# Sparse attention: the order of values, turns and scores alternates between even and odd units

## The diff under test

On TensorE, an even step now runs values, then turns, then scores, and an odd step scores, turns, values; before, every step ran scores, values, turns. The amount of work is the same. The sample's key turns and scorings, before two in one step and none in another, come one in each of steps 1 to 32, right before the prompt's turns. ScalarE copies turned weights before it takes exponentials, and VectorE takes an even step's row maxima after the weights of the next unit. GpSimd's program is not changed.

```diff
--- before.py
+++ after.py
@@ -433,7 +433,7 @@
 
                 return z[:, i // 2, GATE + (i % 2) * SEQ:GATE + (i % 2 + 1) * SEQ]
 
-            KEY_STEPS = {1: [(0, 0), (0, 1)], 2: [(0, 2)], 3: [(0, 3)], 5: [(1, 0), (1, 1)], 6: [(1, 2)], 7: [(1, 3)]}
+            KEY_STEPS = {8 * (b // 2) + 4 * (b % 2) + 1 + q: (b, q) for b in range(NB) for q in range(4)}
             VALUE_STEPS = {49 + 2 * b: b for b in range(NB)}
             PTURN_STEPS = {45: 0, 46: 1, 47: 2}
 
@@ -1254,32 +1254,34 @@
 
                 for n in range(NUNIT):
                     i, j = n // 8, n % 8
-                    if n + 2 < NUNIT:
+                    if n % 2 == 0:
+                        if n >= 3:
+                            values(n - 3)
+                        if j == 6:
+                            cmp_values(i)
+                    elif n + 2 < NUNIT:
                         scores(n + 2)
+                    if n in KEY_STEPS:
+                        sample_keys(*KEY_STEPS[n])
+                    if n == 37:
+                        sample_mask()
+                    if n in PTURN_STEPS:
+                        sample_turn(PTURN_STEPS[n])
+                    if n >= 1:
+                        turn_p(n - 1)
                     if j == 0:
                         cmp_scores(i)
                     if j == 4:
                         turn_cmp(i)
-                    if i < 4:
-                        for b, q in KEY_STEPS.get(j, [])[0:1]:
-                            sample_keys(2 * i + b, q)
-                    if n == 37:
-                        sample_mask()
-                    if n in PTURN_STEPS:
-                        sample_turn(PTURN_STEPS[n])
+                    if j == 2 and i + 1 < HN // 2:
+                        turn_q(i + 1)
                     if n in VALUE_STEPS:
                         sample_values(VALUE_STEPS[n])
-                    if n >= 3:
+                    if n % 2 == 0:
+                        if n + 2 < NUNIT:
+                            scores(n + 2)
+                    elif n >= 3:
                         values(n - 3)
-                    if j == 6:
-                        cmp_values(i)
-                    if n >= 1:
-                        turn_p(n - 1)
-                    if i < 4:
-                        for b, q in KEY_STEPS.get(j, [])[1:2]:
-                            sample_keys(2 * i + b, q)
-                    if j == 2 and i + 1 < HN // 2:
-                        turn_q(i + 1)
                 turn_p(NUNIT - 1)
                 values(NUNIT - 3)
                 sample_fold()
@@ -1551,19 +1553,19 @@
                 exp(1)
                 for n in range(NUNIT):
                     i, j = n // 8, n % 8
+                    if n >= 1:
+                        copy_p(n - 1)
+                    if j == 4:
+                        act.wait_ge(nc_turned, i + 1)
+                        nc.scalar.activation(p_cmpT, ps[:, 7, :], ACT.Copy).then_inc(nc_T, 1)
+                    if j == 2 and i + 1 < HN // 2:
+                        q_copy(i + 1)
                     if n + 2 < NUNIT:
                         exp(n + 2)
                     if j == 1:
                         act.wait_ge(nc_max, i + 1)
                         nc.scalar.activation(p_cmp[:, :, :, 0:NPB], p_cmp[:, :, :, 0:NPB], ACT.Exp).then_inc(nc_exp, 1)
-                    if j == 4:
-                        act.wait_ge(nc_turned, i + 1)
-                        nc.scalar.activation(p_cmpT, ps[:, 7, :], ACT.Copy).then_inc(nc_T, 1)
-                    if n >= 1:
-                        copy_p(n - 1)
-                    if j == 2 and i + 1 < HN // 2:
-                        q_copy(i + 1)
-                    if i < 4 and j in (2, 6) and n < 30:
+                    if i < 4 and j in (3, 7) and n < 30:
                         b = 2 * i + j // 4 + 1
                         load_window("cache_win_k", b, kset[2], sk_turned, 3 * b, sk_loaded[2])
                     if n in (32, 33):
@@ -2092,28 +2094,26 @@
                 gate_weight(0)
                 for n in range(NUNIT):
                     i, j = n // 8, n % 8
-                    if n + 2 < NUNIT:
+                    if n % 2 and n + 2 < NUNIT:
                         row_max(n + 2)
                     if n + 1 < NUNIT:
                         gate_weight(n + 1)
-                    if j == 0:
-                        cmp_max(i)
-                    if i < 4:
-                        for b, q in KEY_STEPS.get(j, [])[0:1]:
-                            sample_keys(2 * i + b, q)
                     if j == 2 and i:
                         mix(i - 1)
+                    if n in KEY_STEPS:
+                        sample_keys(*KEY_STEPS[n])
                     if j == 2:
                         cmp_weights(i)
                     if n in (38, 39, 40):
                         sample_softmax(n - 38)
                     if n in PTURN_STEPS:
                         sample_turn(PTURN_STEPS[n])
+                    if n % 2 == 0 and n + 2 < NUNIT:
+                        row_max(n + 2)
+                    if j == 0:
+                        cmp_max(i)
                     if n in VALUE_STEPS:
                         sample_values(VALUE_STEPS[n])
-                    if i < 4:
-                        for b, q in KEY_STEPS.get(j, [])[1:2]:
-                            sample_keys(2 * i + b, q)
                 mix(HN // 2 - 1)
 
                 dve.wait_ge(n_mix, HN // 2)
```

## What the kernel has to compute

```python
z = _rmsnorm(x, norm_g) @ w_in                     # q, keys and values of three branches, gates
s = einsum('bqghd,bngd->bghqn', qg, cmp_k) * scale # compressed blocks of 32 tokens
p = softmax(where(cmask, s, NEG_INF)) * cmask
o_cmp = einsum('bghqn,bngd->bqghd', p, cmp_v)
...                                                # top 16 blocks of 64 tokens, gathered
ps = softmax(where(smask, einsum('bqghd,bgqkd->bghqk', qg, ksel) * scale, NEG_INF))
o_sel = einsum('bghqk,bgqkd->bqghd', ps, vsel)
pw = softmax(where(wmask, einsum('bqghd,bkgd->bghqk', qg, kw) * scale, NEG_INF))
o_win = einsum('bghqk,bkgd->bqghd', pw, vw)
o = gates[..., 0:1] * o_cmp + gates[..., 1:2] * o_sel + gates[..., 2:3] * o_win
y = x + (o * silu(gate)) @ w_out
```

## Where the time went without the edit

| | before |
|---|---|
| time, median of 3 runs (lowest to highest) | 960.65 us (955.3 to 961.91) |
| span of the profiled execution (its own time is not listed apart from it) | 954.9 us |
| TensorE busy, share of the span | 910.5 us, 95% |
| VectorE, ScalarE, GpSimd busy | 485.2, 292.8, 249.2 us |
| mean granted TensorE clock | 0.986 of full speed |
| 720 to 760 us: TensorE busy, granted clock | 38.63 of 40 us, 1.00 |
| 760 to 800 us: the same | 35.38 of 40 us, 0.96 |
| 800 to 840 us: the same | 34.06 of 40 us, 0.96 |
| 840 to 890 us: the same | 43.55 of 50 us, 1.00 |

### Profiler output for the unedited kernel

The page is one execution under the profiler, slowest core; times in us unless marked ns, Lnnn a source line. Parts: engine busy times, 40 slices in busy tenths (PEclk is TensorE's granted clock), DMA queues, the critical chain, the costliest instruction groups (busy, mean ns, idle before and its releaser), DMA issues.

```text
span 954.9 us, 15899 instructions
## 1 busy us (share of the span) xinstructions
PE 910.5 (95%) x5224; PEld 484.9 (51%) x5224; DVE 485.2 (51%) x965; ACT 292.8 (31%) x716; POOL 249.2 (26%) x353
## 2 busy tenths in 40 slices
PE   8999999999899999999999999999799998888998
PEld 4444444444455543544565676567454444444444
DVE  1148778779445553121224262723677776688311
ACT  6111111113354442032101010423655565655000
POOL 0000223200023340240424242000433446366000
PEclk9999999999899999999999999999799998999999
DMA  9333666593144547782324142130121225032211
GB/s 346 112 130 115 229 230 182 194 294 81 45 134 139 171 154 277 273 209 97 94 84 141 37 138 74 35 91 1 44 68 51 61 74 170 1 89 80 91 45 45
DMA packets 82487, 117.61 MB, mean 123 GB/s; under 512 B 21006, under 2 KB 45790, under 8 KB 82094
## 3 DMA queue, kind: packets, MB, share of 16 engines
q1 hardware_dynamic: 61824, 78.87, 25.1%
q0 software_dynamic: 10944, 29.41, 10.3%
q10 hardware_dynamic: 9648, 8.41, 2.6%
HBM read 108.70 MB, written 11.36 MB: 126 GB/s over the span
## 4 chain that ended last, share of the span: by engine, by line
PE 83%; DVE 5%; DMA 3%; issue 3%; ACT 2%; SPq 1%; POOL 1%; POOLq 1%; ACTq 0%; DVEq 0%
PE ps L732 26%; PE ps L992 11%; PE ps L998 6%; PE ps L1296 6%; PE ps L1015 4%; PE ps L741 4%; PE ps L1054 3%; PE ps L930 3%; PE ps L1166 3%; PE ps L1177 2%; DMA arena<-cache_sb_v 2%; PE ps L908 2%; DVE work L2005 2%; PE ps L880 2%; PE ps L1032 1%
## 5 line engine op out<-in xcount | busy, mean ns | idle before, releaser
L732 PE MATMUL ps<-wring,arena 128*128 128x512 f32 x448 | 195.3, 594 | 1.5 <-issue 1.5
L732 PEld LDWEIGHTS ps<-wring,arena 128*128 128x128 f32 x448 | 84.1, 190 | 104.0 <-issue 103.9
L671 POOL TENSOR_TENSOR z<-z,work 128x1024 f32<-128x1024 f32 (+1 forms) x64 | 80.1, 1254 | 156.3 <-DVE work L2013 155.6
L992 PE MATMUL ps<-wring,z 128*128 128x512 f32 (+2 forms) x320 | 107.1, 490 | 0.0
L1528 ACT ACTIVATE z<-ps,work 128x512 f32<-128x512 f32 (+3 forms) x128 | 66.3, 524 | 73.1 <-DVE work L2005 70.2
L1351 ACT ACTIVATE z<-ps 128x512 f32<-128x512 f32 (+1 forms) x64 | 27.4, 433 | 181.8 <-PE ps L732 147.6
L992 PEld LDWEIGHTS ps<-wring,z 128*128 128x128 f32 x320 | 55.3, 192 | 43.4 <-issue 41.8
L361 POOL DMA_DIRECT2D arena<-cache_sb_k x64 | 34.4, 537 | 161.6 <-DVE work L1648 137.7
L1853 DVE TENSOR_TENSOR arena<-ps,consts 128x512 f32<-128x512 f32 x32 | 30.3, 1020 | 82.3 <-PE ps L1032 82.3
L1810 DVE TENSOR_TENSOR xres<-xres,ps 128x512 f32<-128x512 f32 (+1 forms) x32 | 15.5, 484 | 86.4 <-PE ps L1296 38.9
L2005 DVE TENSOR_REDUCE work<-ps 128x1 f32<-128x512 f32 (+3 forms) x128 | 56.9, 486 | 2.2
(11 more groups left out here) (325 smaller groups left out, 1279.6 us busy)
## 6 DMA issues: line engine op xcount, KB each, us to landing
wring<-w_in SPq DMA_DIRECT2D x12, 2048.0 KB, 10.7
arena<-cache_sb_k POOLq DMA_DIRECT2D x64, 256.0 KB, 3.0
arena<-cache_sb_v SPq DMA_DIRECT2D x64, 256.0 KB, 3.4
wring<-w_out SPq DMA_DIRECT2D x3, 2048.0 KB, 8.0
arena<-cache_sel_k SPq DMA_DIRECT2D x64, 64.0 KB, 1.8
consts<-aux SPq DMA_DIRECT2D x1, 2315.5 KB, 15.8
xres<-x_prompt SPq DMA_DIRECT2D x4, 512.0 KB, 9.4
wring<-w_in SPq DMA_DIRECT2D x2, 1024.0 KB, 8.5
```

The lines of the kernel that those rows point to most:

```text
L671: nc.gpsimd.tensor_tensor(P_u(n), P_u(n), bc(coef(n).unsqueeze(2), [P, 2, (NT - n % NT) * P]), ALU.mult).then_inc(n_scaled, 1)
L732: mm = pe.matmul(ps[:, t, 0:width], stat, mov, start=(k == 0), stop=(k == KT - 1))
L992: mm = pe.matmul(ps[:, bank, at:at + w], normed1(k, t), wring[:, slot, k, lo:lo + w], start=(k == 0), stop=(k == KT - 1))
```

## A guess before measuring

The prediction took TensorE, busy about nine tenths of the 64-unit sparse attention loop (about 205 us) and running in program order, as the bound. Sum: 960.65 - 9 - 5 + 8 = 954.65, so 955 us, range 943 to 965.

## Timing with the edit

New time over old: 1.0118, so slower.

| | before | changed |
|---|---|---|
| time, median (lowest to highest) | 959.07 us (955.3 to 961.91) | 970.62 us (964.4 to 976.73) |
| ratio to before, 95% interval | | 1.0118 (1.0067 to 1.017) |
| span of the profiled execution (its own time) | 954.9 us | 962.7 us (964.4 us) |
| TensorE busy | 910.5 us | 900.8 us |
| TensorE's waits in the loop (686 to 905 us), summed | 21.2 us | 39.1 us |

The change made the kernel slower by 1.2%. In the profiles TensorE is busy 9.7 us less and waits 17.9 us more, 8.2 us together, and the spans differ by 7.8 us. The changed kernel's profile is of its fastest run; the medians lie 11.55 us apart.

The account below looks back on a forecast made before the run.

Parts of the forecast that it names:

- The saving by pairs: TensorE in the sparse attention loop: scores and values of two units side by side, some 63 pairs at 0.15 us, 9 us less.
- The waits removed: TensorE in the loop: compressed weights' wait for GpSimd (2.7 us) and key turns' for ScalarE (2.8 us) ease, 5 us less.
- The clock, which I hoped would recover: Slower clock after the compressed weights' wait for GpSimd, 0.96 in that stretch, may go; within the 5 us less.
- The waits added: TensorE in the loop: even units' scores come a step later, transposes stay in unit n+3; stalls and key turns, 8 us more.
- the chain that I summed for the transposes: Widest unit, scores to transposes: mask, row maxima, next unit's, weights, GpSimd's scaling, about 5.8 us against TensorE work of about 3.9.
- five stalls of 1.3 us: TensorE from unit 32 to 48, where little other work falls in: five stalls near 1.3 us, part of the 8 us more.
- A key turn waiting for the compressed scores to be read: Key turn at the second step of a group: waits about 1 us, four times, part of the 8 us more.
- The strongest counter-case: All 16 widest units stall over 1.5 us for GpSimd, lowering the clock: 24 us against 14 gained, 970 us; slower by over 1%, 0.17.

## Afterwards

### Why the prediction was wrong

The prediction was 955 us, a gain of about 0.6% in a range of 943 to 965. The kernel took 970.62 us, 1.2% more than the 959.07 us before. The main cause is the order of VectorE's program. With two units' scores side by side, VectorE gets their masks, row maxima and weights in one burst (0.43, 1.29, 0.42, 1.02 and about 0.3 us), and its copy of a sample's third key turn out of the shared PSUM bank stood behind it. TensorE waited for that copy 14.0 us in eight waits, and 4.1 us more for VectorE's read of the scoring that follows it. With these two reads moved forward in VectorE's program, and nothing else touched, the kernel took 959.21 us, ratio 1.0009 (0.9985 to 1.0033) to before, and the 18.1 us of waits fell to 6.2.

- **The saving by pairs was right, and well sized.** I took 0.15 us for each of 63 pairs, 9 us. The groups of score and value products are 13.8 us shorter (103.0 to 89.2), but part of that is overlap of neighbouring records that is counted once less. From one start to the next a pair of values saved 0.16 us and a pair of scores 0.20 us, and TensorE's busy time as a whole fell by 9.7 us. The Trainium skill, TensorEngine Tiling (Array Packing), Key Properties, says that changing the tiling mode drains TensorE; the trace agrees, as the same products take these 0.16 to 0.20 us less when they do not stand between full-array work on both sides. It does not separate the drain from loads of weights.
- **The waits removed were mostly right.** I took 5 us less. The compressed weights' wait for GpSimd fell from 2.7 to 0.4 us and the key turns' 2.8 us for ScalarE went. The clock, which I hoped would recover, did not.
- **The waits added were where it failed.** I counted the sample's key jobs as work that covers the latency of the transposes, and priced one wait of theirs, for the compressed scores; I never asked when VectorE would empty the bank that they share. The rows before held the number: the chain that I summed for the transposes, mask to next row maxima, is just what stands ahead of the copy. The net of waits was put at 3 us more (8 added, 5 removed). It measured 17.9 us more in the profiles (21.2 to 39.1), of which 14.0 us were this wait.
- **What I did price came out near, in part by luck.** I had five stalls of 1.3 us for GpSimd's scaling at the transposes in the middle of the loop, 6.5 us. Waits at the transposes rose from 4.8 to 11.5 us, 6.7 more, but of these 4.5 were for GpSimd, in three waits where there had been one, and 2.2 for ScalarE's copies. A key turn waiting for the compressed scores to be read, put at four times 1 us, measured 4.2 us in three.
- **The strongest counter-case had the time by luck and not the mechanism.** It said 970 us, from 16 stalls for GpSimd of over 1.5 us each. There were three waits for it, 5.9 us together.
- **The clock came on top.** The four runs of the changed kernel took 964.4 us at a mean granted clock of 0.982 up to 976.73 us at 0.966; the median of 19 runs of the kernel before was 0.985. How much of the loss the clock makes was not separated from the waits. With only the first of the two reads moved, waits of 2.8 us came up in place of those of 1.75; TensorE's waits summed to 40.9 us, hardly more than 39.1, but scores right behind such a wait took 1.65 instead of 0.92 us, and the kernel took 988.25 us at a mean clock of 0.957.
- **Neither part of the change does this alone.** One key job per step in the old order took 960.7 us, ratio 1.0022 (0.9999 to 1.0045), with 3.8 us of waits for the third copy. The alternation with the key jobs at their old steps took 963.15 us, ratio 1.0055 (1.0029 to 1.0081), without a wait of the scoring for that copy.
- **Even with the cause removed there is no gain.** In the kernel of 959.21 us TensorE is busy 8.2 us less than before (902.3 against 910.5), but waits 28.2 us against 21.5, 12.9 of them at the transposes, and its mean clock is 0.979 in the median against 0.986. So the forecast gain of 0.6% would not have come with the burst's waits gone either.

Open is what the paired values alone are worth: the run for it took 978.01 us, but kept ScalarE's new order, which can hold back exponentials.

### What to carry to other kernels

When two pieces of work are put side by side on one engine, their consumers get them as a burst as well: write down, for each consumer, what now stands ahead of the small jobs (copies out of a shared bank above all) in its program, since they wait for the whole burst, as VectorE's copy did here behind 3.3 us of other work. A job put into a gap as "cover" has a chain of its own, and each link needs the same look as the main one. When a reordering loses, try the consumer's order before giving it up, and move all the links of a chain: moving one of two copies cost 18 us more, moving both gave 11 us back.

### What the runs showed of the hardware

VectorE's multiply of 128x2 elements in SBUF (L2015 in the changed kernel) took 0.16 us as a rule, and longer, mostly 0.80 or 1.16 us, where it fell into one of GpSimd's multiplies. In the kernel with both copies first it started at 727.41 us and ended at 728.57; GpSimd's operation started at 726.66, and one of its size takes 1.89 us, which gives 728.55. The Trainium skill, SBUF — State Buffer, Terms, says that the two engines share a pair of ports which one holds for its whole instruction, while the other waits; the trace agrees to 0.02 us. Not every VectorE instruction was held up. The reciprocal of 128x2 elements just ahead took its usual 0.17 us (727.21 us), and copies out of PSUM kept their 0.68 us (729.25 us in the changed kernel, with GpSimd busy from 729.41).
